# Identity products on TensorE before the first projection, and a new order of the last row block's steps

**Profile.** One profiled execution on the slowest core, in us unless ns is written; L12 is line 12 of the kernel. 1 busy time (PEld: TensorE's weight loads), 2 busy tenths in 40 slices (PEclk: granted clock), 3 DMA queues, 4 the chain that ended last, 5 costly groups with the idle time before them and its releaser, 6 DMA issues.

```text
span 662.3 us, 10938 instructions; the slowest of 8 cores (659.2 to 662.3 us)
## 1 busy us (share of the span) xinstructions
PE 621.8 (94%) x3148; PEld 294.6 (44%) x3208; DVE 339.7 (51%) x584; ACT 345.6 (52%) x574; POOL 267.1 (40%) x319
## 2 busy tenths in 40 slices
PE   1889989999999999999999999999999999999992
PEld 1434754444444444444444444444444444444441
DVE  2377568454544554544445544454445444455554
ACT  4467754555555555555555555555555344444552
POOL 2144445533455325433554336423653336422442
PEclk9999989999999999999999999999999999999998
DMA  8995998823354455433453445454333223232122
GB/s 239 298 324 189 217 264 257 236 66 118 108 141 119 127 128 141 146 116 93 94 159 95 114 127 160 127 128 108 82 116 93 58 70 89 80 111 66 65 95 95
DMA packets 73128, 90.42 MB, mean 137 GB/s; under 512 B 52704, under 2 KB 53728, under 8 KB 73072
## 3 DMA queue, kind: packets, MB, share of 16 engines
q1 hardware_dynamic: 22288, 75.31, 34.5%
q10 hardware_dynamic: 49632, 12.33, 11.5%
q0 software_dynamic: 1152, 2.10, 2.2%
HBM read 62.02 MB, written 17.48 MB: 120 GB/s over the span
## 4 chain that ended last, share of the span: by engine, by line
PE 89%; issue 3%; DMA 2%; DVE 2%; POOL 1%; ACT 1%; SPq 0%; DVEq 0%; POOLq 0%; ACTq 0%
PE PB L426 47%; PE PB L508 17%; PE PB L515 17%; PE PB L523 4%; DMA xn<-xp 2%; PE PB L438 1%; PE TR L445 1%; PE PB L469 1%; PE PB L483 1%; DMA hbT<-hb 1%; POOL xo L1297 0%; POOL sB L1253 0%; POOL sA L1253 0%; DVE hnT L878 0%; POOL st L1213 0%
## 5 line engine op out<-in xcount | busy, mean ns | idle before, releaser
L426 PE MATMUL PB<-hnT,winA 128*128 128x512 bf16 x973 | 223.0, 379 | 4.2 <-ACT winA L763 3.1
L1213 POOL TENSOR_TENSOR st<-st,nh 128x1 f32<-128x1 f32 x99 | 57.0, 576 | 254.1 <-DVE st L861 121.6
L426 PEld LDWEIGHTS PB<-hnT,winA 128*128 128x128 bf16 x992 | 96.5, 98 | 119.2 <-issue 4.6
L515 PE MATMUL PB<-wgb,hbT 128*128 128x512 bf16 x516 | 118.5, 379 | 3.2 <-DVE hbT L885 1.8
L508 PE MATMUL PB<-woutb,yT 128*128 128x512 bf16 x499 | 114.1, 379 | 1.7 <-DVE yT L992 1.2
L426 PE MATMUL PB<-hnT,winB 128*128 128x512 bf16 x502 | 115.0, 379 | 0.7
L1297 POOL TENSOR_TENSOR xo<-xo,th 128x1024 f32<-128x1024 f32 x32 | 75.3, 2352 | 27.5 <-DVE th L899 27.5
L515 PEld LDWEIGHTS PB<-wgb,hbT 128*128 128x128 bf16 x528 | 51.5, 98 | 65.0 <-issue 3.5
L892 DVE TENSOR_TENSOR xo<-PB,xo 128x512 f32<-128x512 f32 x66 | 45.6, 692 | 64.2 <-PE PB L508 61.1
L508 PEld LDWEIGHTS PB<-woutb,yT 128*128 128x128 bf16 x512 | 49.9, 98 | 61.6 <-issue 1.5
L426 PEld LDWEIGHTS PB<-hnT,winB 128*128 128x128 bf16 x512 | 49.7, 98 | 59.3
(11 more groups left out here) (127 smaller groups left out, 588.2 us busy)
## 6 DMA issues: line engine op xcount, KB each, us to landing
xn<-xp SPq DMA_DIRECT2D x32, 512.0 KB, 6.6
xo<-xp SPq DMA_DIRECT2D x32, 512.0 KB, 4.0
yp<-xo SPq DMA_DIRECT2D x31, 512.0 KB, 3.1
xo<-w_in SPq DMA_DIRECT2D x9, 512.0 KB, 10.5
pin<-ppT SPq DMA_DIRECT2D x8, 512.0 KB, 6.3
yT<-w_in SPq DMA_DIRECT2D x6, 512.0 KB, 10.9
woutb<-w_out POOLq DMA_DIRECT2D x8, 256.0 KB, 18.3
th<-w_in SPq DMA_DIRECT2D x3, 512.0 KB, 11.9
```

Of the source, the lines that this page charges most:

```text
L426: mm = e.matmul(dst[:, 0:n], lhsT=wts[:, c, k, r * 128:(r + 1) * 128], rhs=src[:, k, 0:n], start=(k == 0), stop=(k == 7))
L515: mm = e.matmul(b[:, :], lhsT=hbT[:, k, :], rhs=wgb[:, k, hf * 512:(hf + 1) * 512], start=(k == 0), stop=(k == 7))
L1213: e.tensor_tensor(out=col, in0=col, in1=nh[:, :], op=ALU.pow).then_inc(done, 1)
```

**Old kernel.**

- time of the kernel, median of 2 runs: 675.85 us (665.28 and 686.42)
- profiled execution, its own time: 663.98 us
- span of its slowest core (0): 662.3 us
- spans of the 8 cores: 659.2 to 662.3 us
- granted TensorE clock, mean of each core: 0.993 to 0.996
- TensorE matmul busy: 621.8 us, 94%
- VectorE / ScalarE / GpSimd busy: 339.7 / 345.6 / 267.1 us
- moved by DMA: 90.42 MB, mean 137 GB/s
- chain of waits, share of TensorE: 89%

**Reference program.**

```python
hn = rmsnorm(h, g_mix)
hA, bA, cA, zA, vB, zB = split(hn @ w_in)
yA = bA * (causal 3-tap conv(cA * hA) + bias) * silu(zA)
yB = (per-group linear map of (trailing mean of vB - vB)) * pool_scale * silu(zB)
h = h + concat([yA, yB]) @ w_out
h = h + (p @ w_ple) * sigmoid(rmsnorm(h, g_ple) @ w_ple_gate)
y = rmsnorm(h, g_final)          # plus the new states of conv and pooling
```

**Patch.** TensorE gets, behind its wait for the identity matrix, 36 products of that matrix with itself (128 columns each) into the seventh PSUM bank, which the real work overwrites later, and 8 more after each of the first four row blocks' transposes. At the end, ScalarE does the first half of the last block's tanh ahead of the square sum of the block before, whose throwaway output goes to `hn` instead of `th`; VectorE does the statistics of the block before between the two halves of the last block's sum, and the final scaling of the block before only after the last block's statistics.

```diff
--- before.py
+++ after.py
@@ -427,6 +427,11 @@
                                   start=(k == 0), stop=(k == 7))
                 mm.then_inc(done, 1)
 
+            def idle_products(count):
+
+                for _ in range(count):
+                    e.matmul(PB[NB - 1][:, 0:128], lhsT=idb[:, :], rhs=idb[:, :], start=True, stop=True)
+
             def proj_as_landed(n):
 
                 T, src = 512, hnT[0]
@@ -544,8 +549,10 @@
                     ple_half(q, hf)
 
             e.wait_ge(d_idb, 16)
+            idle_products(36)
             for q in range(4):
                 n_transposes(q)
+                idle_products(8)
             for n in range(NALL):
                 i, c = n // 4, n % 4
                 if n < NU:
@@ -846,11 +853,12 @@
                 cast_h(w_at[n])
                 square2_end(w_at[n])
                 tanh(g_at[n])
-            square3(RL - 1)
             e.wait_ge(g_p2, RL + 1)
-            e.wait_ge(a_sq3, RL)
-            for hf in range(2):
-                tanh_half(RL, hf)
+            e.wait_ge(g_add, RL)
+            tanh_half(RL, 0)
+            e.activation(out=hn[(RL - 1) % 2][:, :], in_=xo[:, (RL - 1) % NXO, :], func=AF.Square,
+                         accum_out=st3[:, RL - 1:RL]).then_inc(a_sq3, 1)
+            tanh_half(RL, 1)
             for hf in range(2):
                 square3_half(hf)
 
@@ -1193,15 +1201,15 @@
                     mix_b(n - 1)
             copy_hbT(RL)
             gate_add_last(0)
+            stat3(RL - 1)
             gate_add_last(1)
-            stat3(RL - 1)
-            final(RL - 1)
             a0, a1 = st3[:, RL:RL + 1], st3[:, RL + 1:RL + 2]
             e.wait_ge(a_sq3, RL + 1)
             e.tensor_scalar(out=a0, in0=a0, scalar1=1.0 / D, scalar2=EPS, op0=ALU.mult, op1=ALU.add).then_inc(v_s3a, 1)
             e.wait_ge(a_sq3, RL + 2)
             e.wait_ge(v_s3a, 1)
             e.scalar_tensor_tensor(out=a0, in0=a1, scalar=1.0 / D, in1=a0, op0=ALU.mult, op1=ALU.add).then_inc(v_s3, 1)
+            final(RL - 1)
             e.wait_ge(g_p3, RL + 1)
             for hf in range(2):
                 final_half(hf)
```

**Forecast.** The prediction took the kernel as bound by TensorE, busy 94% of the span. Keeping 0.8 us at the start and 1.0 us at the finish gave 1.8 us less from about 664.6: 662.8 us, range 659 to 669.

**Effect.** The edit saved 0.57% of the run time.

The changed kernel takes 661.25 us (median of its runs, 659.71 to 683.83). The ratio to the kernel before is 0.9943, with a 95% interval of 0.9923 to 0.9962; on the 664.6 us that the prediction started from, that is 3.8 us less (2.5 to 5.1). Of the 12 runs of the kernel before in this comparison two took 664.3 and 665.3 us, nine 685.6 to 687.5 us and one 780.3 us, so their plain median, 686.46 us, says nothing of the change, and the ratio, taken from the fast runs, is the number to use. The time lies within the forecast range; the gain is about twice the 1.8 us that was forecast.

The account below looks back on a forecast made before the run.

Parts of the forecast that it names:

- the projection would be up to 2.6 us shorter: First projection at the start: identity products in TensorE's gaps let it begin warm, up to 2.6 us less.
- free, as forecast: Identity products before and between the first transposes: they fill TensorE's idle gaps and should be nearly free.
- most of it would be given back to the weights' DMA loads: Second unit: its staging loads, independent of these products, land at about 33.5 to 34 us; only 0.8 us is kept.
- The forecast mechanism: Second unit waits for ScalarE's weight conversion, whose staging loads do not come earlier, so most of 2.6 us is lost.
- The finish, forecast at 1.1 us and kept at 1.0: End of the kernel: last halves start 1.1 us earlier, at about 656.9; stores overlap more, so 1.0 us is kept.
- the 0.3 us that was forecast for it: First tanh half at the finish: products ready about 1.0 us earlier, but the second half still waits; only 0.3 us.
- the previous block's scaling stood in the way of the last one: Finish: the previous block's final scaling takes 1.29 us from 655.59, ahead of the last row statistics.
- it would overlap the power on GpSimd at no cost: Finish: put behind the last row statistics, the previous block's scaling overlaps GpSimd's power; last halves start 1.1 us earlier.
- The way to a slower kernel: Start: identity matrix lands after 8 us, 36 slow products delay first transposes 1 to 2 us, nothing warms; 666 us.

**Why the gain was twice the forecast.**

**What made the kernel faster.** The main cause is TensorE's clock in the first projection. With only the identity products added the kernel took 0.9959 of the time before (0.9945 to 0.9972), 2.7 us less; with only the new order at the end 0.9981 (0.9966 to 0.9997), 1.3 us less; both together 0.9943, 3.8 us less. Before, TensorE came to the projection from bursts of 1 us with about 1 us of idle time between them, and its first 512-column products followed each other every 0.43 us, at the 1.2 GHz level. TensorE's own loads of the fixed operand, one ahead of each product, show it (PEld, core 0, before):

```profile
21.01 0.15 PEld L438 LDWEIGHTS PB<-hnT,winA 128*128 128x128 bf16 x1 [0.28 <-issue]
21.44 0.15 PEld L438 LDWEIGHTS PB<-hnT,winA 128*128 128x128 bf16 x1 [0.27 <-issue]
```

The projection took 8.5 to 10.0 us. With the gaps filled its products follow every 0.216 us from the first on, at 2.4 GHz, and it takes 6.9 to 7.2 us. The page "TensorE: Matmul & The Clock Gate" of the Trainium skill, in "Wait — 56ns, not 53.3ns?", puts the spacing of 512-column products at 426.7 and 215.7 ns for the two levels; the traces agree.

**That the projection would be up to 2.6 us shorter was right.** It ends 2.04 us earlier in the median core and is 2.7 us shorter from the slowest core before to the slowest core after. Only the groups of 8 between the transposes do it: with these alone the projection took 6.9 to 7.1 us, with the 36 early products alone 8.4 to 9.9 us, and the second unit was no earlier. All these products were free, as forecast: the projection starts at 19.41 us in the median core before and at 19.40 after. The 36 were also of no use here.

**That most of it would be given back to the weights' DMA loads was wrong.** This is the step that failed: of the 2.6 us at most that the start could bring, 0.8 us was kept in the sum, and 2.7 us was measured with the identity products alone; in the median core 1.68 us of the lead is still there at the second unit. The second unit waits for ScalarE's conversion of two staged weights. Their landing time was worked out with 10.9 us from issue to landing, the median of six loads of that buffer over the whole kernel. The DMA view cut to the issues between 22 and 23.9 us, in the kernel before, has 8.0 us for the two loads meant:

```profile
yT<-w_in SPq DMA_DIRECT2D x2, 512.0 KB, 8.0
```

They landed at about 31 us and not at 33.5 to 34. The conversions started at 33.44 because ScalarE's program puts them behind the first unit's own steps, which wait for TensorE; the row has no idle time before it.

```profile
33.44 2.55 ACT L763 ACTIVATE winA<-yT,prm_sb 128x512 bf16<-128x512 f32 x4
```

So the conversions moved with the projection, to 30.58 in the changed kernel's slowest core:

```profile
30.58 2.55 ACT L770 ACTIVATE winA<-yT,prm_sb 128x512 bf16<-128x512 f32 x4
```

A DMA share near 1.0 says that the engines are full, not that this load comes last. The forecast mechanism does exist at a smaller size. TensorE waits 1.70 us for these conversions in all eight cores before, and 2.10 to 2.96 us in four of them after. In core 3 of the changed kernel ScalarE waits 0.61 and 0.29 us for the two loads,

```profile
29.95 1.34 ACT L770 ACTIVATE winA<-yT,prm_sb 128x512 bf16<-128x512 f32 x2 [0.61 <-DMA yT<-w_in]
...
31.58 1.34 ACT L770 ACTIVATE winA<-yT,prm_sb 128x512 bf16<-128x512 f32 x2 [0.29 <-DMA yT<-w_in]
```

and in the median core 0.36 of the 2.04 us is gone by the second unit. In core 1 the longer wait, 2.33 us, was also followed by the lower clock: its 16 products took 5.30 us instead of 3.61.

**What the prediction did not have: a give-back at 84 us.** At about 84 us TensorE waits for the rows of the last sample transposes. Of a lead of 1.98 us there 0.92 us is left at the next unit, and 1.36 us at the first output product behind it, as a wait of 0.55 us for ScalarE at 92 us falls away in the cores that come later. At the last gate product it is 1.79 us; where the rest comes back was not traced. Both kernels reach these transposes 13.46 us behind the first sample product, on ScalarE's and GpSimd's chain. Behind the wait the granted clock fell to the lower level in two cores before and in seven after. With 48 identity products put into the wait it fell in none, and the median core ended 0.7 us earlier. How large the give-back is against the kernel before is less sure, as it rests on single profiles: with the start as before and only the new finish, the clock fell there in four cores, and the next unit came 2.98 us behind the transposes in the median core, where the kernel before has 2.23 and the changed kernel 3.80. It is not the lead itself that lengthened the wait: with the 36 early products alone, which give no lead, TensorE also waits 3.1 to 3.3 us there, and the clock falls in four cores. Before, seven of the eight cores spent 0.3 to 1.4 us of the same idle time in a pause 6 to 9 us earlier, for which the profile shows no cause and which it puts down to issue:

```profile
76.88 0.72 PE L483 MATMUL PB<-hnTS,winA 128*128 128x128 bf16 x10
78.71 3.17 PE L483 MATMUL PB<-hnTS,winA 128*128 128x128 bf16 x54 [1.11 <-issue]
...
86.10 0.61 PE L445 MATMUL TR<-idb,hn 128*128 128x128 bf16 x8 [1.98 <-ACT hn L634]
```

(core 2, before; the clock stays at 1.00). What that pause is, and why it goes when instructions are added ahead of it, stays open.

**That the slowest core gains more than the median** is part of the size. The time is that of the slowest core, and before, the two slowest were the two with the longest projection (9.51 and 10.02 us against 8.5 to 9.0) and with the clock falling at 84 to 90 us. The identity products take the spread out of the first: 6.9 to 7.2 us on every core. How much of the 2.7 us is that, against 1.55 us at the end of the median core (659.90 to 658.35) with the products alone, single profiles only suggest.

**The finish, forecast at 1.1 us and kept at 1.0, was half of that in the traces.** From the last gate product to the last scaling it is 9.39 instead of 10.05 us, and the stores give back 0.1, so 0.5 us. The new tanh order brought 0.24 us of the 0.3 us that was forecast for it: the last square sum is over 7.31 us behind the last gate product instead of 7.55. That the previous block's scaling stood in the way of the last one was read rightly too. What failed is that it would overlap the power on GpSimd at no cost: the power took 1.50 us beside it and 0.55 without it, so the last scaling started 0.95 us later than it could: with that scaling cut to one column of 1024, it came 0.96 us behind the last statistics instead of 1.92. The page "GPSIMD Engine Reference" of the Trainium skill, in "Key points", has GpSimd share its SBUF interfaces with VectorE, with contention while a VectorE instruction has two SBUF inputs. By that, the trace agrees: the scaling reads both `xo` and `gfin`. The timed 1.3 us of the finish alone (0.2 to 2.3) tells 0.5 and 1.0 not apart.

**The way to a slower kernel did not come about.** The identity matrix landed at 4.9 to 6.0 us, not behind 8.

**What to carry to other kernels.**

For a load that is said to bound a stage, take the landing of that very load and look at whether the instruction that uses it sat idle before it; a median over all loads of the buffer can be off by more than the whole effect. Products that keep TensorE's clock up belong directly ahead of the work that is to profit, and every later wait of TensorE is worth the same look (here waits of 2.3 to 3.4 us were followed by the lower clock in some cores), since an earlier gain can be lost there. A short instruction on GpSimd is not free beside a long two-input one on VectorE: if the short one is on the path that sets the end, put the long one elsewhere.

**What the runs showed of the hardware that was not expected.**

- The windows view gives a granted clock of 1.00 for the kernel before from 11.30 to 20.00 us and from 20.00 to 27.00 us, though its products come every 0.43 us from 20.2 to about 25 us. With the identity products in place the same view has 0.61 for the first stretch in three cores, 0.80 in one and still 1.00 in the other four. At the start of a trace, read the clock from the spacing of the products.

```profile
11.30:20.00 8.70, 4.05 (x32) 3.10 (x32) 6.26 (x14) 4.71 (x9) 2.74 (x3) 1.00 1.01 335
20.00:27.00 7.00, 6.75 (x20) 2.63 (x22) 1.93 (x6) 3.83 (x7) 1.78 (x4) 1.00 0.95 293
```

- A wait of TensorE of the same length, at the same place, was followed by the lower clock in some cores of an execution and not in others. With waits of 3.1 to 3.45 us it was so in 7 of 8 cores of the changed kernel, in all 8 with its start alone, in 4 of 8 with the 36 early products alone, and in 6 of 8 with the eights alone. In the kernel before waits of 2.54 and 2.79 us were followed by it, and waits of 2.54, 2.81 and 3.06 us were not.
- A power on one column took 1.50 us on GpSimd instead of 0.55 beside a 1.29 us instruction of VectorE with two tensor inputs, and 0.97 us at 11.07 us of the kernel before, beside a 0.75 us scaling with one.
